# Sparse attention: both value products of a pair of units in the even turn

## The edit

The value products of both parts now stand together in the even turn; the odd turn has none. Nothing is added or left out, and no wait is changed.

```diff
                     nsa_pv(0, 1)
-                nsa_pv(u // 2 - 1, u % 2)
+                if u % 2 == 0:
+                    for y in range(2):
+                        nsa_pv(u // 2 - 1, y)
                 if u >= len(UNITS) - 3:
```

## What the kernel has to compute

```python
s_s = jnp.einsum('bqkgd,bqknjd->bqkgnj', qrb, k_sel) * scale
p_s = masked_softmax(s_s, m_s[:, :, :, None], axis=(-2, -1))
o_s = jnp.einsum('bqkgnj,bqknjd->bqkgd', p_s.astype(v_sel.dtype), v_sel)
...
s_w = jnp.einsum('bqkgd,bwkd->bqkgw', qrb, kwb) * scale
p_w = masked_softmax(s_w, m_w[None, :, None, None, :])
o_w = jnp.einsum('bqkgw,bwkd->bqkgd', p_w.astype(vwb.dtype), vwb)
o = gb[..., 0:1] * o_c + gb[..., 1:2] * o_s + gb[..., 2:3] * o_w
```

## Baseline

| | |
|---|---|
| time, median of 3 runs | 667.16 us (666.56 to 670.13) |
| the profiled execution's own time | 667.75 us |
| its span | 666.0 us |
| TensorE busy over the span | 637.5 us (96%) |
| VectorE busy over the span | 537.0 us (81%) |
| ScalarE busy over the span | 416.8 us (63%) |
| turns 4 to 15 of the attention | about 103 to 146 us from the start |

### Its profile

How to read it: one execution, slowest core, us unless ns; L and a number is a source line. 1 busy time by engine, 2 the same in 40 slices (tenths; PEclk the granted TensorE clock), 3 DMA queues, 4 the chain that set the end, 5 groups by cost and what they waited for, 6 DMA issues and landing times.

```text
span 666.0 us, 10816 instructions
## 1 busy us (share of the span) xinstructions
PE 637.5 (96%) x3626; PEld 533.8 (80%) x3626; DVE 537.0 (81%) x988; ACT 416.8 (63%) x814; POOL 19.1 (3%) x69
## 2 busy tenths in 40 slices
PE   7999988999999999999999999979999999999994
PEld 6998775577888888888887888768888888888893
DVE  4588578965998888888887556787798888888886
ACT  6554367745876666666667454673876666666655
POOL 1100000000000000000002000050000000000000
PEclk9999989999999999999999999989999999999998
DMA  7775020026365555555524545305445555555521
GB/s 268 246 271 218 6 122 2 21 108 224 132 221 192 190 189 195 188 191 192 192 106 148 193 170 186 127 1 199 183 168 210 195 190 193 186 195 192 189 82 64
DMA packets 21441, 109.01 MB, mean 164 GB/s; under 512 B 2592, under 2 KB 2976, under 8 KB 12448
## 3 DMA queue, kind: packets, MB, share of 16 engines
q1 hardware_dynamic: 21120, 108.36, 45.1%
q10 hardware_dynamic: 288, 0.22, 0.1%
HBM read 107.52 MB, written 1.05 MB: 163 GB/s over the span
## 4 chain that ended last, share of the span: by engine, by line
PE 79%; DVE 13%; ACT 3%; issue 2%; DMA 1%; POOL 1%; SPq 0%; DVEq 0%; ACTq 0%
PE psU L531 20%; PE psA L400 13%; PE psA L402 12%; PE psA L401 12%; PE psU L536 10%; DVE stat L1745 2%; DVE win_lo L1395 2%; DMA stage<-in_w_group 1%; DVE win_lo L1479 1%; DVE arena L1505 1%; DVE arena L1774 1%; PE psU L707 1%; PE psU L722 1%; PE psA L690 1%; PE psU L909 1%
## 5 line engine op out<-in xcount | busy, mean ns | idle before, releaser
L531 PE MATMUL psU<-hA,win_hi 128*128 128x512 f32 x608 | 190.7, 395 | 0.0
L536 PEld LDWEIGHTS psU<-hA,win_lo 128*128 128x128 f32 x608 | 114.2, 188 | 26.6
L536 PE MATMUL psU<-hA,win_lo 128*128 128x256 f32 x608 | 119.4, 278 | 0.0
L1479 DVE TENSOR_TENSOR win_lo<-stage,win_hi 128x1024 fp32r<-128x1024 f32 x89 | 108.8, 1222 | 5.8 <-ACT win_hi L1047 5.7
L1047 ACT ACTIVATE win_hi<-stage 128x1024 fp32r<-128x1024 f32 x92 | 96.0, 1050 | 7.4 <-PE psA L402 5.6
L531 PEld LDWEIGHTS psU<-hA,win_hi 128*128 128x128 f32 x608 | 95.3, 189 | 3.2 <-issue 0.4
L1395 DVE TENSOR_TENSOR win_lo<-stage,win_hi 128x1024 fp32r<-128x1024 f32 (+3 forms) x59 | 66.3, 1160 | 25.4 <-ACT win_hi L984 25.1
L1505 DVE SCALAR_TENSOR_TENSOR arena<-arena,prm 128x255 f32<-128x255 f32 (+1 forms) x168 | 77.2, 480 | 3.7 <-ACT arena L1059 0.7
L400 PE MATMUL psA<-wout_hi,act_hi 128*128 128x512 f32 x176 | 69.4, 394 | 1.2 <-DVE act_lo L1544 1.0
L984 ACT ACTIVATE win_hi<-stage 128x1024 fp32r<-128x1024 f32 (+3 forms) x56 | 53.5, 1003 | 25.1 <-PE psA L402 16.9
L401 PE MATMUL psA<-wout_lo,act_hi 128*128 128x512 f32 x176 | 68.7, 390 | 0.0
(11 more groups left out here) (247 smaller groups left out, 1068.9 us busy)
## 6 DMA issues: line engine op xcount, KB each, us to landing
stage<-in_w_ffn_in SPq DMA_DIRECT2D x44, 1024.0 KB, 5.4
stage_out<-in_w_ffn_out SPq DMA_DIRECT2D x44, 516.0 KB, 3.5
stage<-in_w_kv SPq DMA_DIRECT2D x8, 1024.0 KB, 5.1
stage<-in_w_group SPq DMA_DIRECT2D x5, 1024.0 KB, 4.9
stage<-in_w_nsa_out SPq DMA_DIRECT2D x4, 1024.0 KB, 5.0
stage<-in_w_dq SPq DMA_DIRECT2D x4, 1024.0 KB, 4.8
stage<-in_w_dout SPq DMA_DIRECT2D x4, 1024.0 KB, 4.8
stage<-in_w_phi SPq DMA_DIRECT2D x2, 1024.0 KB, 4.9
```

The costliest lines, as they stand in the source:

```text
L531: mm(o, win_hi[:, slot, cs], hA[:, k, :, :].rearrange("p a q -> p (a q)"), start=k == 0, stop=False)
L536: last = mm(o[:, 0:S], win_lo[:, slot, cs], hA_hi[:, k2, :], start=False, stop=k2 == KT - 1)
L1479: last = dve.tensor_tensor(win_lo[:, slot, cs], stage[:, slot, cs], win_hi[:, slot, cs].bitcast(F32), sub)
```

## Measured

New time over old: 1.0052, so slower.

The kernel with the change takes 671.28 us (median of 19 executions) against 667.25 us for the kernel before (median of 19). The medians lie 4.03 us apart. The ratio, taken over the executions without one of 2218 us, is 1.0052, 95% interval 1.004 to 1.0064: slower by 2.7 to 4.3 us.

The account below looks back on a forecast made before the run. TensorE and VectorE were taken as almost equally full, with TensorE alone setting the pace in the tail. 667.2 + 3.8 - 1.0 gave about 670.0 us, put at 669.6 us for possible slack; range 667.0 to 671.4 us.

Parts of the forecast that it names:

- work neither comes nor goes: Turns 4 to 15: work is neither added nor removed, so whom the new order makes wait decides the time.
- a wait of about 1.45 us in turns 5 and 9: VectorE waits for odd-turn scores delayed by the second half of the products: about +1.45 us in each turn.
- TensorE idling ahead of the transposes: Odd turns: transposes follow VectorE's delayed scaling, so TensorE idles where the products used to stand; no separate size given.
- a wait of about 1.45 us in turn 13: Turn 13: VectorE waits about 1.45 us for the delayed scores; about +0.9 us was counted.
- the sum: Whole kernel: 667.2 us before, +3.8 us from turns 5, 9 and 13, -1.0 us in the tail, about 670.0 us.
- each following pair of the first block gives some back: Pairs of the first query block: earlier scores and a smaller half bring some time back; no separate size given.
- The tail's gift: From 133.5 us TensorE alone sets the pace; turn 13's half, already done, gives back about 1.0 of its 1.45 us.
- 0.4 us taken off the sum for slack: VectorE may find slack counted as lost, so the likeliest time was 669.6 us instead of about 670.0 us.
- The strongest rival: Products fill TensorE's wait before turn 13's transposes, leaving less tail, scores' delay hidden: 666.0 us; faster by over 0.5%: 0.03.

## Looking back

### Why the kernel became slower, and where the prediction held

The attention is a loop over 16 units of work. In turn u TensorE issues the scores of unit u + 2, then the transposes of unit u, then value products of an earlier pair of units. "The stretch" below runs from VectorE's maximum of unit 6, in turn 4, to TensorE's first work behind the output projection. The lag of a maximum is how much later than in the kernel before it starts, counted from that of unit 6. The tail is what follows the last maximum, that of unit 15 in turn 13.

**The main cause.** The second half of a pair's value products was put ahead of the next unit's scores. VectorE works in order, takes the maxima of those scores next, and had little or no slack there. In the trace its waits for scores grew from 1.9 to 4.9 us, and the stretch grew from 59.12 to 61.63 us. With both halves of the products still in the even turn but those scores issued between them the kernel took 667.06 us against 667.33 us before (ratio 1.0002, interval 0.9986 to 1.0017), so the late scores are shown to be the cause, and not the emptier odd turn. Moving only three groups of scores, those behind the pairs of the second query block, was enough (ratio 1.0003, interval 0.9982 to 1.0024), and making the change for those pairs alone gave the whole loss (670.53 us, ratio 1.0068), for the other pairs alone none (666.62 us, ratio 0.9996).

**What held.** The prediction said that work neither comes nor goes and that the order decides; it named the odd turn's scores, a wait of about 1.45 us in turns 5 and 9, and TensorE idling ahead of the transposes behind it. Measured: VectorE's wait grew by 1.30 us in turn 5 (1.00 to 2.30) and by 1.53 us in turn 9 (0 to 1.53), and behind turn 5 TensorE then idled 1.79 us ahead of the transposes.

**Terms that were off.** It also expected a wait of about 1.45 us in turn 13, for which the sum had +0.9 us. The wait was 0.39 us and the lag grew by 0.48 us, from 2.59 to 3.07: in the kernel before those scores had been ready 0.87 us ahead of their maximum, against 0.2 us in turn 9. The lag ahead of the tail was thus 3.07 us and not 3.8. It said that each following pair of the first block gives some back. The lag was 1.30 us at unit 8, rose to 2.07 at unit 9 and fell to 1.06 at unit 10, but turn 9 took that again: at unit 11 it was 2.66 us, against 2.44 with the change made for the second block alone. Behind the last such pair it did not fall (2.61 us at unit 12, 2.59 at unit 14). The tail's gift was 0.56 us (3.07 to 2.51) and not 1.0, and the reason given for it, that TensorE alone sets the pace there and half of turn 13's products are already done, carries only a part. With the change made for the second block alone the tail gave back 0.22 us; made for the first block alone, where turn 13's products are not touched, the stretch became 0.35 us shorter. TensorE did not set the pace alone: in the changed kernel it idled 1.36 us for VectorE ahead of the transposes of unit 14, where it had not idled before. The lag was forecast 0.7 us too large and the tail's gift 0.4 us too large, and these errors work against each other: 2.8 us was added up and 2.51 us measured in the trace. That the two are close is partly luck.

**The step that failed.** The forecast of 669.6 us was 2.4 us above the kernel before, with 0.4 us taken off the sum for slack. In the trace that is near the 2.51 us measured. The executions were slower than that: the median was 671.28 us, 4.03 us above the kernel before, 1.7 us above the forecast and only 0.1 us inside the range of 667.0 to 671.4. A change within 0.5% had been given 0.65 and a slowdown by more 0.32; the ratio of 1.0052, with an interval of 1.004 to 1.0064, lies on the border, a little to the side held less likely. What the sum had put at nothing, without a reason, is TensorE's clock. A second trace of the changed kernel shows what it can cost: behind the new idle gap the granted clock fell to 0.50, that is 1.2 GHz, and this cost 1.6 us. Over the executions the mean granted clock was 0.9898 with the change (18 executions) and 0.9915 without (29, taken beside later runs); in a second comparison, taken side by side, 0.9889 (12) against 0.9909 (22). Within the executions of one kernel, time falls by about 0.44 us for each 0.001 of clock. So, as an estimate from these runs, 0.8 to 0.9 us of the loss goes with the clock. That line leaves 3.0 us at equal clock in the first comparison and 2.6 us in the second, against 2.5 us in the trace; the 0.5 us left over in the first is not explained. That the change makes such falls more frequent is suggested by these means and by one trace; it is not shown, and what brings a fall about in one execution and not in another, after the same gap, is open.

**The strongest rival**, 666.0 us, because the products would fill TensorE's wait ahead of the transposes of turn 13 and leave less for the tail, needed the scores' delay to be hidden. The products did fill that wait, which went from 0.76 us to nothing, but the gap came back one turn later as the 1.36 us ahead of the transposes of unit 14, and the scores' delay was not hidden. With the scores' delay taken away 0.15 us was still lost, and nothing was gained: TensorE's products were then missed behind the transposes for a little, as VectorE waited 0.58 us for exponentials that the later transposes had held up.

### What to carry to other kernels

In a pipeline of engines that work in order, look for whom the next engine waits before moving work about within one engine: a group of products without a deadline belongs behind the piece that another engine takes next, even where the turn after it becomes emptier. Here the emptier turn cost 0.15 us in the trace and the late scores 2.4 us more (2.51 - 0.15). When two engines are both 90% busy or more, read the slack that the next piece of work has, from the end of the producer's last piece to the start of the consumer's first, and read it in each turn: where it was 0.2 us or none, the 1.45 us put in front came through almost whole, and where it was 0.87 us the wait was 0.39 us. The reverse does not follow: issuing the scores earlier still, ahead of both halves, gained nothing (668.09 us, ratio 1.0017, interval 1.0002 to 1.0031), as TensorE then came to the next scores no sooner and VectorE waited for those.

### What the runs showed of the hardware that was not expected

The fall of the granted clock is not bound to the gap. The kernel before has one that begins between 92 and 93 us and ends at about 96 us, with TensorE busy all the time ahead of it; with the three groups of scores moved, the same work, which no edit touches, was granted the full clock throughout, and this profiled execution had the shortest span of all, 664.1 us. The windows of the kernel before, then of that run:

```profile
90.00:92.00 2.00, 2.00 (x20) 2.00 (x19) 0.57 (x3) 2.00 (x10) 0.00 (x0) 1.00 0.00 0
92.00:94.00 2.00, 2.00 (x17) 1.65 (x17) 1.23 (x2) 0.13 (x1) 0.00 (x0) 0.63 0.00 0
94.00:96.00 2.00, 2.00 (x10) 1.70 (x8) 0.84 (x2) 0.00 (x0) 0.00 (x0) 0.52 0.00 0
```

```profile
90.00:92.00 2.00, 2.00 (x21) 2.00 (x20) 0.16 (x1) 1.72 (x8) 0.00 (x0) 1.00 0.00 0
92.00:94.00 2.00, 2.00 (x21) 1.69 (x20) 1.63 (x3) 0.00 (x0) 0.00 (x0) 1.00 0.00 0
94.00:96.00 2.00, 1.66 (x15) 0.83 (x14) 1.93 (x6) 1.85 (x6) 0.00 (x0) 1.00 0.00 0
```

How long the fall lasts here differs too. In the two traces of the changed kernel it lasted from about 92.8 to 96 us and from about 91 to 97.6 us, and the maximum of unit 6 behind it started at 102.17 and 104.95 us. Two executions of one kernel were thus 2.78 us apart before the changed part was reached, more than the 2.51 us that the changed order costs; how much of the 2.78 us is the clock was not separated. The seven profiled executions with one fall or none up to the end of the attention span 664.1 to 667.4 us, the one with a second fall 671.8 us. The Trainium skill, TensorE: Matmul & The Clock Gate, What's actually happening (Part 1), says that a hardware monitor sets the clock by how busy the engine has been lately. One trace agrees, with the fall behind the gap of 1.79 us. The other trace with the same gap has no fall there, and the fall at 92 us, with TensorE busy 2.00 of 2.00 us in the two microseconds ahead, does not show it either.
